# Hybrid encoder block on eight cores: the next tile's norm two slots later in the first FFN, rotary heads ahead of the gate in slot 0, write-backs, stores and key loads moved

## Chip, cores, metric

One Trainium2 chip, all 8 cores, one sequence of the batch on each. No core talks to another. The metric is the device time in microseconds (us) of the slowest core.

## What is computed

```python
def reference(x, positions, ...):          # x: (8, 4096, 1024) f32, one layer
...
    f = swiglu(rms_norm(h, g_ffn1_pre[l]), w_ffn1_gate[l], w_ffn1_up[l], w_ffn1_down[l])
    h = h + 0.5 * rms_norm(f, g_ffn1_post[l])
    m = hybrid_mixer(rms_norm(h, g_mix_pre[l]), positions, ...)   # RG-LRU heads | MLA heads
    h = h + rms_norm(m, g_mix_post[l])
    f = swiglu(rms_norm(h, g_ffn2_pre[l]), w_ffn2_gate[l], w_ffn2_up[l], w_ffn2_down[l])
    h = h + 0.5 * rms_norm(f, g_ffn2_post[l])
...
def swiglu(x, w_gate, w_up, w_down):
    return (jax.nn.silu(x @ w_gate) * (x @ w_up)) @ w_down
```

Width 1024, FFN width 2816, 8 attention heads with 64 plain and 32 rotary dimensions, 4 chunks of recurrence (LRU) channels, attention causal by chunks of 64.

## The kernel before

**Tiles and slots.** A core holds its sequence transposed, features on partitions, and works through 16 tiles `n`: 0 to 7 are the first FFN on the 8 time tiles of 512, 8 to 15 the second FFN on the same. Each tile has 30 slots `s`. In slots 0 to 21 TensorE makes one 128-row block of gate and one of up (16 matmuls of 128x512, line 1209); in slots 22 to 29 one 128-row block of the down product (22 matmuls, line 1224). A slot of gate and up alone is 3.46 us of TensorE.

**What rides beside.** The mixer of time tile `i` is spread over the slots that follow it: `active(n, s)` gives for a slot the pairs `(i, v)` with `v = s` for tile n-1 and `v = 30 + s` for tile n-2, and `first_part(i, v)` on each engine says what is done at step v. Of it the prediction names: the post norm of the FFN and the residual (v 1 to 11, VectorE `finish`, lines 1667 and 1670), the mixer's pre norm (squares on ScalarE at v 5 to 12, line 1327, rstd at v 15, the eight multiplies of `XM` on VectorE at v 16, line 1716), the input projections (v 18 to 23, `project`, line 1234), the eight query heads (v 26 to 29 on TensorE, line 1282), the keys (v 30 to 33, line 1289), and the LRU steps. Rotary of the heads: VectorE makes two products of 32x512 for each head (lines 1756 and 1757) into one of two buffer pairs `QM[h % 2]`, GpSimd adds them (line 915) and stores the head; so head h waits for GpSimd's add of head h-2 (`s_qr`). ScalarE copies the head's other 64 rows (line 1447). A head's PSUM bank is free when both are done (`released`, kind "qp"). Heads 6 and 7 are v 30, that is slot 0 of the tile after. There TensorE, after its gate and up blocks, makes one key block and then `wx` and `wg` of LRU chunk 2, whose banks heads 6 and 7 held.

**Norms.** The next FFN tile's input norm (`next_norm`) is: eight squares on ScalarE (two a slot), four adds on VectorE, one sum on TensorE over the partitions (line 1150), `rstd` on ScalarE (lines 1333 and 1335, Ln and Exp), and `normed`, eight multiplies on VectorE (line 1651). The gate's activation is line 1506 (Silu, tiles 0 to 6) or 1508 (Tanh, from tile 7), its product with up line 1848, or lines 1852 and 1855. ScalarE loads a table when the function's set changes.

**PSUM.** In tiles 1 to 6 gate, up and down blocks take banks 0, 1, 2 in turn, all else banks 3 to 7: `BANK` and `BEFORE` are computed from `unit_order`, so a block waits for the one three before it. Up of slot s waits for the gate's activation of slot s-1, gate of slot s for the product of slot s-2.

**Order on the DMA queues.** Tile 0 reads the f32 weights by GpSimd's queue (line 1053 and 1059, cast to bf16 on the way). SyncE writes them back as bf16 (`store_down` line 760, `store_gate_up` line 756); later tiles read those through a ring of four buffers in SBUF, `load_blocks` (lines 781, 783), each load waiting for the block four before. The down blocks 12 to 15 of tile 0 take over the buffers of blocks 7 to 10, so their loads wait for the write-back of those. SyncE's queue runs in program order, slot by slot: block loads, then `load_input`, `store`, `load_input_again`, `load_h1` (the residual of the mixer's post norm in tiles 7 and 8), `load_residual`. GpSimd's queue carries key, query and weight loads (`load_keys` lines 964 to 968) and the stores of heads, keys and values.

**Attention** runs between the FFN matmuls from tile 7 on; attention `a` = 3 begins in slot 22 of tile 9. `LATE` is tiles 7 and 8.

## Time and profile before

| | us |
|---|---|
| median of 3 runs | 3018.5 |
| lowest, highest of them | 3015.38, 3257.04 |
| the profiled execution | 3018.05 |
| its span, slowest core (4) | 3016.1 |
| spans of the 8 cores | 2989.8 to 3016.1 |
| mean granted TensorE clock of core 4, of all | 0.979, 0.978 to 0.985 |

The span runs from a core's first to its last instruction; the 1.95 us between it and the execution's own time lie outside. All rows below are of core 4. A clock of 0.979 means that TensorE was granted its full 2.4 GHz for most of the span and 1.2 GHz for short stretches.

### The profile page before, as it was taken

How to read it: one execution, taken by the hardware profiler on the slowest of the kernel's cores; microseconds unless marked ns; L12 is line 12 of the kernel's file. 1: busy time of each engine (PE TensorE's matmuls, PEld its weight loads, DVE VectorE, ACT ScalarE, POOL GpSimd, SP SyncE). 2: the span in 40 equal slices, each digit the busy share in tenths (PEclk: the TensorE clock that was granted, in tenths of full speed). 3: DMA queues.
4: the chain of work that ended last, by engine and by line, in shares of the span. 5: the costliest groups of instructions: out<-in, count | busy, mean ns of one | idle time of the engine just before them, and what ended most of it. 6: DMA issues, size and time to landing. Idle time of an engine off the chain costs nothing.

```text
span 3016.1 us, 46889 instructions; the slowest of 8 cores (2989.8 to 3016.1 us)
## 1 busy us (share of the span) xinstructions
PE 2793.8 (93%) x12760; PEld 1270.8 (42%) x12760; DVE 1480.6 (49%) x2427; ACT 1786.3 (59%) x2950; POOL 322.9 (11%) x473
## 2 busy tenths in 40 slices
PE   7899999999999997888889899999999999999997
PEld 3344444444444443333334344444444444444443
DVE  4245556465555658657556625425425314414442
ACT  2235756566666656447468566585685785687321
POOL 1102111020202031032032100000000000000000
PEclk9999999999999999989999999999999999999998
DMA  9996656566666665865764735536326325423664
GB/s 173 216 261 172 181 164 191 168 168 187 175 178 177 187 180 149 184 197 159 182 184 144 246 101 162 179 101 198 124 93 208 108 86 167 127 72 128 193 211 146
DMA packets 180518, 499.66 MB, mean 166 GB/s; under 512 B 24012, under 2 KB 24268, under 8 KB 179192
## 3 DMA queue, kind: packets, MB, share of 16 engines
q1 hardware_dynamic: 153840, 399.62, 43.0%
q0 software_dynamic: 25856, 96.00, 15.5%
q8 instruction: 120, 1.97, 0.3%
q14 instruction: 126, 1.03, 0.1%
q10 hardware_dynamic: 576, 1.05, 0.1%
HBM read 455.70 MB, written 108.27 MB: 187 GB/s over the span
## 4 chain that ended last, share of the span: by engine, by line
PE 67%; DMA 12%; DVE 7%; ACT 6%; issue 5%; POOL 2%; DVEq 0%; ACTq 0%; SPq 0%; POOLq 0%
PE ps L1209 24%; PE ps L1224 17%; PE ps L1180 7%; PE ps L1189 7%; PE ps L1234 6%; PE ps L1307 3%; DMA gu1b<-AR 2%; DMA AR<-gu 2%; DMA AR<-dn 2%; DMA AR<-gu2b 2%; DMA AR<-h 1%; PE ps L1150 1%; DVE AR L1667 1%; PE ps L1282 1%; ACT L1333 1%
## 5 line engine op out<-in xcount | busy, mean ns | idle before, releaser
L1209 PE MATMUL ps<-AR 128*128 128x512 bf16 x5632 | 1362.9, 383 | 88.2 <-DVE AR L1852 34.9
L1209 PEld LDWEIGHTS ps<-AR 128*128 128x128 bf16 x5632 | 549.0, 98 | 746.6 <-issue 139.5
L1224 PE MATMUL ps<-AR 128*128 128x512 bf16 x2816 | 720.2, 381 | 16.4 <-DMA AR<-dn1b 7.3
L1391 ACT ACTIVATE AR<-ps 128x512 bf16<-128x512 f32 (+3 forms) x1152 | 623.1, 566 | 161.0 <-PE ps L1180 119.7
L1180 PE MATMUL ps<-AR 96*128 96x512 bf16 (+4 forms) x1152 | 421.4, 366 | 47.8 <-ACT AR L1391 34.1
L1189 PE MATMUL ps<-AR 128*96 128x512 bf16 (+3 forms) x1152 | 420.9, 365 | 4.9 <-DVE AR L1828 4.5
L1224 PEld LDWEIGHTS ps<-AR 128*128 128x128 bf16 x2816 | 274.7, 98 | 335.8 <-issue 32.5
L1852 DVE SCALAR_TENSOR_TENSOR AR<-AR,ps 128x512 f32<-128x512 f32 x198 | 135.8, 686 | 418.5 <-ACT AR L1508 417.3
L1848 DVE TENSOR_TENSOR AR<-AR,ps 128x512 bf16<-128x512 f32 x154 | 105.4, 686 | 310.7 <-ACT AR L1506 169.2
L1346 ACT ACTIVATE AR<-ps 128x512 f32<-128x512 f32 x192 | 113.9, 593 | 225.4 <-PE ps L1224 115.7
L1508 ACT ACTIVATE AR<-ps 128x512 f32<-128x512 f32 x198 | 117.7, 594 | 217.7 <-PE ps L1209 209.6
L1234 PE MATMUL ps<-AR 128*128 128x512 bf16 x896 | 217.8, 395 | 21.6 <-DVE AR L1757 18.2
L1189 PEld LDWEIGHTS ps<-AR 128*96 128x96 bf16 x1152 | 143.7, 125 | 140.7 <-issue 11.7
L1180 PEld LDWEIGHTS ps<-AR 96*128 96x128 bf16 (+1 forms) x1152 | 111.6, 97 | 205.5 <-issue 82.0
L1506 ACT ACTIVATE AR<-ps 128x512 f32<-128x512 f32 x154 | 91.3, 594 | 179.5 <-PE ps L1209 173.4
L1327 ACT ACTIVATE AR<-AR 128x512 bf16<-128x512 f32 x192 | 115.9, 625 | 124.2 <-DVE AR L1670 115.9
L1855 DVE SCALAR_TENSOR_TENSOR AR<-AR,ps 128x512 bf16<-128x512 f32 x198 | 136.1, 687 | 101.3 <-PE ps L1209 85.5
L1641 DVE TENSOR_TENSOR AR<-AR 128x512 bf16<-128x512 bf16 x208 | 95.6, 461 | 129.3 <-ACT AR L1327 128.9
L1670 DVE TENSOR_TENSOR AR<-AR 128x512 f32<-128x512 f32 x192 | 132.9, 692 | 42.4 <-DVE AR L1667 31.9
L1819 DVE STREAM_TRANSPOSE AR<-ps 32x512 f32<-32x512 f32 x64 | 45.6, 713 | 216.4 <-PE ps L1189 215.0
L1234 PEld LDWEIGHTS ps<-AR 128*128 128x128 bf16 x896 | 90.3, 102 | 140.6 <-issue 45.7
L1327 ACT ACTIVATE AR<-ps 128x512 bf16<-128x512 f32 x232 | 138.1, 595 | 17.8 <-PE ps L1150 17.8
(140 smaller groups left out, 2278.3 us busy)
## 6 DMA issues: line engine op xcount, KB each, us to landing
AR<-gu2b SPq DMA_DIRECT2D x176, 512.0 KB, 4.2
AR<-gu1b SPq DMA_DIRECT2D x132, 512.0 KB, 4.5
AR<-dn2b SPq DMA_DIRECT2D x128, 352.0 KB, 3.0
AR<-dn1b SPq DMA_DIRECT2D x112, 352.0 KB, 3.7
h<-AR SPq DMA_DIRECT2D x128, 256.0 KB, 4.6
AR<-h SPq DMA_DIRECT2D x128, 256.0 KB, 5.0
AR<-xT SPq DMA_DIRECT2D x116, 256.0 KB, 5.5
AR<-woutb SPq DMA_DIRECT2D x32, 512.0 KB, 4.6
```

The source lines that it names most:

```text
L1180: e.matmul(ps[:, qlo:T], lhsT=key(a, h, kc, rows), rhs=query(a, h, rows, qlo), start=True, stop=True).then_inc(s_s, 1)
L1189: e.matmul(ps[0:96, qlo:T], lhsT=values_and_ones(a, kc, h), rhs=pt(a, t)[:, qlo:T], start=kc == 0, stop=kc == nkc - 1).then_inc(s_pv, 1)
L1209: ins = e.matmul(ps, lhsT=Wv[:, o:o + 128], rhs=XN[kc], start=kc == 0, stop=kc == 7)
L1224: ins = e.matmul(ps, lhsT=Wv[:, o:o + 128], rhs=HID[j], start=j == 0, stop=j == 21)
L1234: ins = e.matmul(ps, lhsT=Wv[:, o + 128 * kc:o + 128 * kc + 128], rhs=XM[kc], start=kc == 0, stop=kc == 7)
L1327: e.activation(out=squares(m)[c], in_=src, func=AF.Square).then_inc(s_sql if group(m) else s_sq, 1)
L1346: e.activation(out=dst[c], in_=bank(key), func=AF.Copy)
L1391: e.activation(out=pt(a, t)[:, qlo:T], in_=ps[:, qlo:T], func=AF.Exp, scale=SCALE).then_inc(s_p, 1)
L1508: e.activation(out=SG[J % 2], in_=bank(("g", n, s)), func=AF.Tanh, scale=0.5).then_inc(s_si, 1)
L1670: e.tensor_tensor(out=H, in0=H, in1=res, op=ALU.add).then_inc(s_h, 1)
L1852: e.scalar_tensor_tensor(out=SG[J % 2], in0=SG[J % 2], scalar=1.0, in1=bank(("g", n, s)), op0=ALU.add, op1=ALU.mult).then_inc(s_sg, 1)
L1855: e.scalar_tensor_tensor(out=HID[s], in0=SG[J % 2], scalar=0.5, in1=bank(("u", n, s)), op0=ALU.mult, op1=ALU.mult).then_inc(s_hid, 1)
```

## The change

It moves work and waits; no instruction is added or taken away, but for four waits on SyncE.

1. In tiles 1 to 6 the next tile's norm comes two slots later on every engine: ScalarE's squares in slots 17 to 20 (before 15 to 18), VectorE's adds in 18 to 21 (16 to 19), TensorE's sum after slot 22 (20), ScalarE's rstd in 23 (21), VectorE's eight multiplies in 24 (22). With it SyncE's reload of the residual input (`load_input_again`) goes from slots 23 and 24 to 25 and 26. Tile 0 keeps its places.
2. VectorE does the mixer's `first_part` ahead of the product of gate and up in slot 0 of every tile. Before it did so only in slots with attention. This reaches tiles 2 to 8.
3. In tile 0 SyncE writes back down blocks 0 to 10 as before, then waits until all 38 weight loads have landed, then writes back blocks 11 to 15.
4. In tiles 7 and 8 `load_h1` and the stores of the mixer's result are one slot later, and in tile 7 `load_input_again` too.
5. On GpSimd's queue, for attention 3 to 6, `load_keys(a + 1)` stands behind the wait for half of the scores of `a` and `load_yl(a)`; before it stood ahead of that wait.

```diff
@@ side_units
-    if n < NF - 1 and s == (20 if n < LATE[0] else 23 if n in LATE else 22):
+    if n < NF - 1 and s == (20 if n == 0 else 23 if n in LATE else 22):
         out.append(("ss", "pre", n + 1))
@@ block.sync
-                for k in range(16):
+                for k in range(11):
+                    store_down(k)
+                for k in range(12, 16):
+                    e.wait_ge(d_w0[(22 + k) % 8], 16 * ((22 + k) // 8 + 1))
+                for k in range(11, 16):
                     store_down(k)
...
-                        if n < NT - 1 and 23 <= s < 25:
-                            for c in range(4 * (s - 23), 4 * (s - 23) + 4):
+                        if n < NT - 1 and 25 <= s < 27:
+                            for c in range(4 * (s - 25), 4 * (s - 25) + 4):
                                 load_input_again(n, c)
...
-                                if s in (13, 14):
-                                    for c in range(4 * (s - 13), 4 * (s - 13) + 4):
+                                if s in (14, 15):
+                                    for c in range(4 * (s - 14), 4 * (s - 14) + 4):
                                         load_h1(n, c)
-                                if 19 <= s < 23:
-                                    store("postm", a, 2 * (s - 19))
-                                    store("postm", a, 2 * (s - 19) + 1)
+                                if 20 <= s < 24:
+                                    store("postm", a, 2 * (s - 20))
+                                    store("postm", a, 2 * (s - 20) + 1)
...
@@ block.gpsimd
                 for a in range(3, NT):
-                    if a < NT - 1:
-                        load_keys(a + 1)
                     e.wait_ge(s_s, pairs_before(a) + 16 * (a + 1))
                     load_yl(a)
                     if a < NT - 1:
+                        load_keys(a + 1)
                         e.wait_ge(s_s, pairs_before(a + 1))
@@ block.scalar next_norm
-                        if 15 <= s < 19:
-                            for c in (2 * (s - 15), 2 * (s - 15) + 1):
+                        first = 15 if n == 0 else 17
+                        if first <= s < first + 4:
+                            for c in (2 * (s - first), 2 * (s - first) + 1):
...
-                        if s == 21:
+                        if s == (21 if n == 0 else 23):
@@ block.vector next_norm
-                        if 16 <= s < 20:
-                            add(("pre", n + 1), s - 16)
-                        if s == 22:
+                        first = 16 if n == 0 else 18
+                        if first <= s < first + 4:
+                            add(("pre", n + 1), s - first)
+                        if s == (22 if n == 0 else 24):
                             normed(n + 1, 0, 8)
@@ block.vector
-                        if t1 > t0:
+                        mixers_first = t1 > t0 or s == 0
+                        if mixers_first:
                             for i, v in active(n, s):
                                 first_part(i, v)
...
-                        if t1 == t0:
+                        if not mixers_first:
```

Slot 0 of tile 4 on VectorE before. Line 1641 is the last add of tile 3, 1848 the product of gate and up, 1756 and 1757 the rotary products of heads 6 (ps5) and 7 (ps6), 1765 a copy for the LRU:

```order
L1641 TENSOR_TENSOR AR<-AR 128x512
L1848 TENSOR_TENSOR AR<-AR,ps1 128x512
L1756 TENSOR_TENSOR AR<-ps5,AR 32x512
L1757 TENSOR_TENSOR AR<-ps5,AR 32x512
L1756 TENSOR_TENSOR AR<-ps6,AR 32x512
L1757 TENSOR_TENSOR AR<-ps6,AR 32x512
L1765 COPY AR<-HALO 128x3
L1848 TENSOR_TENSOR AR<-AR,ps0 128x512
```

The same place with the change, where the file's lines are 4 higher:

```order
L1645 TENSOR_TENSOR AR<-AR 128x512
L1760 TENSOR_TENSOR AR<-ps5,AR 32x512
L1761 TENSOR_TENSOR AR<-ps5,AR 32x512
L1760 TENSOR_TENSOR AR<-ps6,AR 32x512
L1761 TENSOR_TENSOR AR<-ps6,AR 32x512
L1769 COPY AR<-HALO 128x3
L1852 TENSOR_TENSOR AR<-AR,ps1 128x512
L1852 TENSOR_TENSOR AR<-AR,ps0 128x512
```

The four rotary products and the copy have gone ahead of the product of gate and up of slot 0.

Slots 15 to 18 of tile 2 on ScalarE before. Line 1506 is the gate's activation of slots 15, 16, 17 and 18, 1333 and 1335 the mixer's rstd, 1490 and 1492 an LRU step, 1327 two squares of the next norm:

```order
L1506 ACTIVATE AR<-ps 128x512
L1333 ACTIVATE AR<-ps 128x512
L1335 ACTIVATE AR<-AR 128x512
L1327 ACTIVATE AR<-AR 128x512 x2
L1506 ACTIVATE AR<-ps 128x512
L1490 ACTIVATE AR<-AR 128x512
L1492 ACTIVATE AR<-AR 128x512
L1327 ACTIVATE AR<-AR 128x512 x2
L1506 ACTIVATE AR<-ps 128x512
L1327 ACTIVATE AR<-AR 128x512 x2
L1506 ACTIVATE AR<-ps 128x512
L1327 ACTIVATE AR<-AR 128x512 x2
```

With the change, where lines are 3 higher:

```order
L1509 ACTIVATE AR<-ps 128x512
L1336 ACTIVATE AR<-ps 128x512
L1338 ACTIVATE AR<-AR 128x512
L1509 ACTIVATE AR<-ps 128x512
L1493 ACTIVATE AR<-AR 128x512
L1495 ACTIVATE AR<-AR 128x512
L1509 ACTIVATE AR<-ps 128x512
L1330 ACTIVATE AR<-AR 128x512 x2
L1509 ACTIVATE AR<-ps 128x512
L1330 ACTIVATE AR<-AR 128x512 x2
```

The squares of slots 15 and 16 are gone from there, those of slots 17 and 18 are now the first two pairs, and the last two pairs stand in slots 19 and 20.

Slots 21 to 25 of tile 3 on VectorE before. Line 1848 is the last product of gate and up, 1641 adds of squares, 1651 the next tile's normalised input, 1765 a copy for the LRU, 1738 and 1739 the rotary key, 1742 the query latent's norm:

```order
L1848 TENSOR_TENSOR AR<-AR,ps0 128x512
L1641 TENSOR_TENSOR AR<-AR 128x512
L1651 SCALAR_TENSOR_TENSOR AR<-AR,VEC 128x512 x8
L1641 TENSOR_TENSOR AR<-AR 128x512
L1765 COPY AR<-HALO 128x3
L1738 TENSOR_TENSOR AR<-ps7,AR 32x512
L1739 TENSOR_TENSOR AR<-ps7,AR 32x512
L1742 TENSOR_TENSOR AR<-AR 128x512 x3
```

With the change:

```order
L1852 TENSOR_TENSOR AR<-AR,ps0 128x512
L1645 TENSOR_TENSOR AR<-AR 128x512 x3
L1769 COPY AR<-HALO 128x3
L1655 SCALAR_TENSOR_TENSOR AR<-AR,VEC 128x512 x8
L1742 TENSOR_TENSOR AR<-ps7,AR 32x512
L1743 TENSOR_TENSOR AR<-ps7,AR 32x512
L1746 TENSOR_TENSOR AR<-AR 128x512 x3
```

The eight multiplies now stand directly ahead of the rotary key.

## Rows read from the trace of the kernel before

**Rows 1.** The page: busy time over the span, and HBM traffic over it.

```profile
PE 2793.8 (93%) x12760; PEld 1270.8 (42%) x12760; DVE 1480.6 (49%) x2427; ACT 1786.3 (59%) x2950; POOL 322.9 (11%) x473
...
HBM read 455.70 MB, written 108.27 MB: 187 GB/s over the span
```

**Rows 2.** TensorE's timeline, slot 0 of tiles 2, 4, 8: start, us, what, [idle before].

```profile
299.67 5.30 PE L1234 MATMUL ps<-AR 128*128 128x512 bf16 x16 [2.37 <-DVE AR L1757]
...
628.94 3.61 PE L1234 MATMUL ps<-AR 128*128 128x512 bf16 x16 [2.37 <-DVE AR L1757]
...
1342.84 6.51 PE L1234 MATMUL ps<-AR 128*128 128x512 bf16 x16 [3.16 <-DVE AR L1757]
```

**Rows 3.** Timelines of ScalarE, VectorE and GpSimd, slot 0 of tile 4.

```profile
626.33 1.06 ACT L1447 ACTIVATE AR<-ps 64x512 bf16<-64x512 f32 x2
...
628.10 0.69 DVE L1757 TENSOR_TENSOR AR<-ps,AR 32x512 f32<-32x512 f32 x1
...
623.57 1.28 POOL L915 TENSOR_TENSOR AR<-AR 32x512 bf16<-32x512 f32 x1
...
625.98 1.29 POOL L915 TENSOR_TENSOR AR<-AR 32x512 bf16<-32x512 f32 x1
```

**Rows 4.** TensorE's timeline, slots 14, 17, 18 of tile 4, slot 18 of tile 6.

```profile
689.18 3.61 PE L1209 MATMUL ps<-AR 128*128 128x512 bf16 x16 [1.74 <-DVE AR L1848]
...
703.14 3.61 PE L1209 MATMUL ps<-AR 128*128 128x512 bf16 x16 [0.84 <-ACT AR L1506]
708.75 1.89 PE L1209 MATMUL ps<-AR 128*128 128x512 bf16 x8 [2.00 <-ACT AR L1506]
...
1034.43 3.35 PE L1209 MATMUL ps<-AR 128*128 128x512 bf16 x8 [2.00 <-ACT AR L1506]
```

**Rows 5.** ScalarE's timeline, slots 16 and 17 of tile 4.

```profile
705.56 1.13 ACT L1327 ACTIVATE AR<-AR 128x512 bf16<-128x512 f32 x2
...
708.01 0.60 ACT L1506 ACTIVATE AR<-ps 128x512 f32<-128x512 f32 x1
```

**Rows 6.** ScalarE, slot 19 of tile 4; all three, slots 22 to 25 of tile 3.

```profile
717.69 0.60 ACT L1506 ACTIVATE AR<-ps 128x512 f32<-128x512 f32 x1 [6.53 <-PE ps L1209]
...
578.26 0.59 ACT L1327 ACTIVATE AR<-ps 128x512 bf16<-128x512 f32 x1
...
572.78 5.39 DVE L1651 SCALAR_TENSOR_TENSOR AR<-AR,VEC 128x512 bf16<-128x512 f32 x8 [2.28 <-ACT AR L1335]
...
584.29 0.69 DVE L1738 TENSOR_TENSOR AR<-ps,AR 32x512 f32<-32x512 f32 x1 [4.84 <-PE ps L1234]
...
589.50 3.62 PE L1234 MATMUL ps<-AR 128*128 128x512 bf16 x16
```

**Rows 7.** TensorE at down blocks 12, 13 of tile 0; DMA queues, 140 to 149.4 us.

```profile
139.70 2.53 PE L1224 MATMUL ps<-AR 128*128 128x512 bf16 x11 [1.45 <-DMA AR<-dn]
144.36 5.04 PE L1224 MATMUL ps<-AR 128*128 128x512 bf16 x22 [2.13 <-DMA AR<-dn]
...
q0 software_dynamic: 418, 1.04, 75.5%
q1 hardware_dynamic: 349, 0.89, 25.1%
```

**Rows 8.** TensorE, slot 23 of tile 7; the DMA issue of 1265.05 us, KB, us to landing.

```profile
1285.61 7.41 PE L1224 MATMUL ps<-AR 128*128 128x512 bf16 x22 [7.25 <-DMA AR<-dn1b]
...
AR<-dn1b SPq DMA_DIRECT2D x1, 352.0 KB, 20.4
```

**Rows 9.** ScalarE's timeline, slot 4 of tile 7: its copy of a key block.

```profile
1140.49 0.60 ACT L1453 ACTIVATE AR<-ps 128x512 bf16<-128x512 f32 x1 [2.21 <-DMA KTd<-AR]
```

**Rows 10.** TensorE, VectorE and GpSimd in slots 18 to 21 of tile 9.

```profile
1733.80 2.98 PE L1209 MATMUL ps<-AR 128*128 128x512 bf16 x8 [4.23 <-DVE AR L1852]
...
1729.90 0.69 DVE L1670 TENSOR_TENSOR AR<-AR 128x512 f32<-128x512 f32 x1 [2.78 <-DMA AR<-h]
...
1718.83 0.71 POOL L964 DMA_DIRECT2D AR<-KTd  x1 [0.61 <-issue]
```

More of the change, by code:

```diff
@@ L852, in _ @@
                             if n in LATE:
-                                if s in (13, 14):
-                                    for c in range(4 * (s - 13), 4 * (s - 13) + 4):
+                                if s in (14, 15):
+                                    for c in range(4 * (s - 14), 4 * (s - 14) + 4):
                                         load_h1(n, c)
-                                if 19 <= s < 23:
-                                    store("postm", a, 2 * (s - 19))
-                                    store("postm", a, 2 * (s - 19) + 1)
-                                if n == NT - 1 and 25 <= s < 27:
-                                    for c in range(4 * (s - 25), 4 * (s - 25) + 4):
+                                if 20 <= s < 24:
+                                    store("postm", a, 2 * (s - 20))
+                                    store("postm", a, 2 * (s - 20) + 1)
+                                if n == NT - 1 and 26 <= s < 28:
+                                    for c in range(4 * (s - 26), 4 * (s - 26) + 4):
                                         load_input_again(n, c)
```

## The prediction

> **What bounds the kernel now.** I read the page first, then TensorE's timeline with its idle stretches, and at each of them the timelines of the engine that it waited for. TensorE is busy for 93% of the span [rows 1], so what the change can win is in the rest: 222 us of idle and the stretches in which TensorE runs at half its clock. In tiles 2 to 6 the same idle returns in each of the five tiles: 2.37 us in slot 0 for a bank that VectorE's rotary product frees [rows 2], then 0.84 and 2.00 us in slots 17 and 18 for the gate's activation on ScalarE [rows 4]. Three more (1.03, 0.45 and 1.74 us, slots 10 to 14) lie ahead of what the change moves; I leave them as they are. The reader is to see that none of the engines is full there: ScalarE itself waits 6.53 us for TensorE one slot after its late activation [rows 6]. It is the place of the work that costs, not its amount.
>
> Half clock shows in the same rows. Sixteen projection matmuls take 3.61 us behind the wait of tile 4 and 5.30 behind that of tile 2 [rows 2]: 1.7 us for a stretch at 1.2 GHz. Seven of the ten waits of 2.37 and 2.00 us are followed by such a stretch, the first at 299.67 [rows 2], the last at 1034.43, where 8 matmuls take 3.35 instead of 1.89 [rows 4]; none of the shorter ones is, not even the 1.74 us ahead of slot 14, with 3.61 for 16 matmuls behind it [rows 4].
>
> **Heads ahead of the gate, tiles 2 to 6.** In tile 4 TensorE could go on at 626.57 and goes on at 628.94 [rows 2], when head 6's second product, begun at 628.10, is done [rows 3]. Put first, head 6 waits for two others. Its buffer pair is free when GpSimd has added head 4, at 623.57 + 1.28 = 624.85; two products of 0.70 end at 626.3. ScalarE's copy of its other rows, which the change leaves behind the gate's activation, is the first of two begun at 626.33 and ends near 626.9 [rows 3]. So TensorE starts near 627.0 and waits 0.45. Head 7 needs GpSimd's add of head 5, 625.98 + 1.29 = 627.27, and ends at 628.7, just as the first projection (1.73) does. I take 1.9 less 0.1 for that, 1.8 us a tile, 9.0 us for five; the ends are 0 and 11.9. The product of gate and up is pushed to 628.7, 2 us later than before; the block that needs its bank is the gate of slot 2, ten us on, so it costs nothing.
>
> **The same in tiles 7 and 8: nothing.** The wait is 3.16 us in both, and behind that of tile 8 the matmuls take 6.51 [rows 2]. But GpSimd spends the next ten us on issuing key loads, adds heads 6 and 7 and stores the keys only then, and ScalarE's next key copy stands at 1140.49 behind such a store, 2.21 us [rows 9]. That store's time does not hang on VectorE's heads; what TensorE gains in slot 0 it gives back in slot 4. I take 0; the other end is 3.16 + 3.16 + 2.9 of clock = 9.2.
>
> **The norm two slots later.** Two squares (1.13) stand ahead of the activation of slot 17 [rows 5] and two more ahead of that of slot 16, on a ScalarE that has no idle between them. Without them slot 16's begins 1.1 us sooner and slot 17's, at 708.01 now, 2.2 sooner. TensorE's up block of slot 18 begins 0.74 after that row's start, at 708.75 [rows 4], and would be ready 2.84 sooner, so 0.6 to 0.9 us of wait is left: 2.1 us a tile, five tiles, 10.5 us; ends 0 and 14.2. The four squares go to slots 19 and 20. There ScalarE idles 6.53 us ahead of slot 19 [rows 6]. The adds on VectorE are 0.42 us each, and one goes from slot 16, where it stood behind the mixer's eight multiplies, to a slot with less. The last three steps change place with work of the mixer: the eight multiplies of `normed`, 5.39 us at 572.78 in tile 3, now stand directly ahead of the rotary key at 584.29 [rows 6]. In slot 23 rstd stands behind ScalarE's evacuation that ends at 578.85 [rows 6]; with a table load of 1.28 (the price of each in ScalarE's timeline) and Ln and Exp, 1.3 together, it ends at 581.4, the multiplies end at 586.9 and the rotary key at 588.2. TensorE needs its bank for the second projection of the pair at 589.50, that is at 591.2 [rows 6]: 3 us of slack. The same slack is left for the bank of the sum. The reload of the residual input is eight DMAs of 256 KB, issued two slots later and used in slot 4 of the next tile, over 40 us on. Cost 0. In tile 1, which has no wait of this kind, nothing.
>
> **Clock.** If the waits of 2.37 and 2.00 shrink to 0.5 and 0.7, they are shorter than all those behind which the clock fell here. Seven stretches of 1.7 us: 11.9 us; the ends are 0 and 11.9.
>
> **Tile 0.** The loads of down blocks 12 and 13 arrive late by 1.45 and 2.13 us. Between 140 and 149.4 us the loads (queue q0) have 75.5% of the DMA engines' time and the write-backs (q1) 25.1% [rows 7]. The five that move are of that second share, apart from the first one, which runs beside block 12. A quarter off the 10 us from the issue of the loads of 13 to 15 to their landing is 2.5 us. I take 2.7; the ends are 0 and the whole of the waits from block 12 on, 3.7. What is hidden: tile 1's write-backs start later by up to 1.8 MB, yet TensorE reads none of them before slot 19, some 60 us on. The Trainium skill ("DMA: Bandwidth & Descriptors", Queues, rings and completion order) says that each DMA engine takes turns between the queues that have work. By that rule alone a load beside a store would run at half speed and the waits would go altogether, 3.7 instead of 2.7; the shares in the rows are three to one, so the trace agrees with the turns but not with equal ones.
>
> **Tiles 7 and 8, DMA.** In slot 23 of tile 7 TensorE waits 7.25 us for a down block of 352 KB that took 20.4 us to land [rows 8]; its 22 matmuls then take 7.41 us. Ahead of it in SyncE's queue stand two pairs of stores, after the change one; GpSimd's weight load and two conversions, which hold it up most, stay. 0.5 MB at the 187 GB/s of the whole span [rows 1] is 2.7 us, an estimate. I take 2.0; the ends are 0 and 7.25 + 2.5 of clock. `load_h1` a slot later: those loads stand behind the late weight blocks, not ahead. 0.
>
> **Keys in tile 9.** GpSimd issues the key load of attention 4 at 1718.83, and in it VectorE waits 2.78 us for a residual (and 0.77 for the next), with TensorE's 4.23 us behind it; its 8 matmuls take 2.98 [rows 10]. After the change that load (1.4 MB) comes near 1800, where neither waits. 3.5 of wait and 0.5 of clock: 4.0; the ends are 0 and 5.3. For attentions 5 and 6 nothing is late before, nor after.
>
> **The sum.** 9.0 + 10.5 + 11.9 + 2.7 + 2.0 + 4.0 = 40.1 us off the profiled execution's 3018.05 (span 3016.1 and 1.95 around it) is 2978. That core is the slowest of eight and has seven of the half-clock stretches; after the change another may be, so I add 2: 2980. The median of the runs, 3018.5, is the profiled time within 0.5 us. Lowest: all terms at their upper end, 11.9 + 9.2 + 14.2 + 11.9 + 3.7 + 9.8 + 5.3 = 66, 2952. Highest without a new wait: heads and norm at their values, nothing of the clock and the DMAs, 2999; all at 0, 3018.
>
> **The rivals.**
> A, the forecast: waits and half clock go; 2980. 50%.
> B, the waits go, the clock does not follow, or its low stretches turn up at the next wait. For: three of ten waits had none, so it hangs on more than the wait. Against: no wait of 1.74 or less is followed by one. 2980 + 11.9 = 2992. 20%.
> C, ScalarE stays the bound and the squares make slots 19 and 20 late. For: it has projections, squares and a table switch there. Against: 6.53 us of idle ahead of slot 19 [rows 6]. Without the norm's 10.5 and its four clock stretches (6.8), 2997. 12%.
> D, tiles 7 and 8 keep their 9.2 us and the down block comes in time: 2980 - 9.2 - 5.3 = 2965. 12%.
> E, slower. The new place of rstd and `normed` has 3 us of slack before TensorE waits for the rotary key's bank, in six tiles. If rstd came two slots (13 us) later than I have it, each tile would wait 10: 3018 - 40 + 60 = 3038. It decides from 3 us and turns the sign at about 10. Against: rstd needs only the sum, which TensorE ends 5 us before. 3%.
> F, the heads put first wait for GpSimd and hold up the gate, so that neither gains: minus heads and their clock stretches and C's loss, 3010. 3%.
>
> **Range and chances.** 2960 to 3003 takes in A to C and most of D and leaves out some 2 in 10. Faster by over 2%, below 2958: 6%, the lower end of D. Slower by over 2%, above 3078: 2%, a worse E. Within 2%, about what a measurement of this kernel can tell from no change: 92%.
>
> **What would show it.** Steps right: slot 0 of tiles 2 to 6 with a wait of 0.4 to 0.7 us whose releaser is ScalarE's head copy; 0.6 to 0.9 us in slot 18 and none in slot 17; no long matmul rows behind them; a mean clock of core 4 near 0.983 instead of 0.979; at the blocks 12 and 13 of tile 0 together under 1.5 us; no DMA wait of VectorE in slots 18 to 21 of tile 9; slot 4 of tile 7 still waiting for the key store, longer than before. Wrong: a new wait behind line 1739's or the sum's bank in slots 23 and 24, waits of ScalarE in slots 19 and 20, or tiles 2 to 6 of the same length as now (about 164 us each in tiles 2 and 3).

## The result and the profile after

| | before | changed |
|---|---|---|
| median of 8 runs, us | 3018.01 | 2977.56 |
| lowest of them | 3013.71 | 2969.57 |
| ratio | | 0.9862, interval 0.9849 to 0.9876 |
| mean span of the 8 cores in the profiled execution | 3004.6 | 2964.5 |
| spans of the cores | 2989.8 to 3016.1 | 2952.9 to 2975.3 |

The change takes 1.38% off, 40.5 us between the medians. In some executions the cores of one die have a lower clock throughout: the medians here and below hold such executions, the ratios don't, and from a trace of one the other die alone is read.

The first view is the list of cores of the changed kernel: span and mean granted clock.

```profile
core 0: 2975.3 us, clock 0.985
...
core 4: 2972.9 us, clock 0.983
```

Core 4, the slowest before, is 43.2 us shorter, and core 0 is the slowest now. All rows below are of core 4. Where a mean over the cores stands, it is worked out from the traces of all eight: a tile lasts from its first gate matmul to that of the next.

| tile | 0 | 1 | 2 to 6 | 7 | 8 | 9 | 10 to 14 |
|---|---|---|---|---|---|---|---|
| before, us | 129.1 | 141.3 | 816.0 | 220.5 | 238.7 | 232.2 | 1068.0 |
| changed | 128.5 | 140.5 | 787.7 | 221.8 | 233.3 | 227.2 | 1066.2 |

28 of the 40 us in the mean of the cores come from tiles 2 to 6, 10 from tiles 8 and 9. Slot 0 of tile 4 in the timelines of TensorE, VectorE, ScalarE and GpSimd (start us, length, what, in brackets the idle time before it and what ended it):

```profile
612.07 3.64 PE L1237 MATMUL ps<-AR 128*128 128x512 bf16 x16 [0.59 <-ACT AR L1450]
```

```profile
609.86 0.69 DVE L1760 TENSOR_TENSOR AR<-ps,AR 32x512 f32<-32x512 f32 x1 [2.18 <-POOL AR L919]
610.56 0.70 DVE L1761 TENSOR_TENSOR AR<-ps,AR 32x512 f32<-32x512 f32 x1
...
614.64 0.69 DVE L1852 TENSOR_TENSOR AR<-AR,ps 128x512 bf16<-128x512 f32 x1
```

```profile
611.24 1.06 ACT L1450 ACTIVATE AR<-ps 64x512 bf16<-64x512 f32 x2
```

```profile
608.48 1.28 POOL L919 TENSOR_TENSOR AR<-AR 32x512 bf16<-32x512 f32 x1
```

This is the chain: GpSimd's add of head 4 ends at 609.76, VectorE's products follow at once and end at 611.26, ScalarE's copy of the head, begun at 611.24, ends last, and TensorE's wait of 2.37 us [rows 2] is one of 0.59 that this copy ends. The product of gate and up has moved to 614.64 and nobody waits for it.

Slots 14 to 18 of tile 4, TensorE and then ScalarE:

```profile
672.34 3.61 PE L1212 MATMUL ps<-AR 128*128 128x512 bf16 x16 [1.73 <-DVE AR L1852]
...
676.66 12.25 PE L1212 MATMUL ps<-AR 128*128 128x512 bf16 x56
689.83 1.89 PE L1212 MATMUL ps<-AR 128*128 128x512 bf16 x8 [0.93 <-ACT AR L1509]
```

```profile
684.52 0.60 ACT L1509 ACTIVATE AR<-ps 128x512 f32<-128x512 f32 x1
685.13 1.28 ACT L1493 ACT_TABLE_LOAD   x1
686.43 0.63 ACT L1493 ACTIVATE AR<-AR 128x512 f32<-128x512 f32 x1
687.15 0.63 ACT L1495 ACTIVATE AR<-AR 128x512 f32<-128x512 f32 x1
687.80 1.28 ACT L1509 ACT_TABLE_LOAD   x1
689.09 0.60 ACT L1509 ACTIVATE AR<-ps 128x512 f32<-128x512 f32 x1
...
698.78 0.60 ACT L1509 ACTIVATE AR<-ps 128x512 f32<-128x512 f32 x1 [6.53 <-PE ps L1212]
```

Slot 17 has no wait left, slot 18 has 0.93 where [rows 4] have 2.00. What stands ahead of its activation now is the LRU step with two table loads, 3.96 us from 685.13 to 689.09; no square is among it. Each table switch costs 1.31 us there, from the end of one activation to the start of the next. The Trainium skill ("ScalarE: Activation LUTs", What ACT_TABLE_LOAD costs) gives a load of some 1283 ns and a drain of some 1380 ns for every switch; these rows have the load, 1.28 us, and no such drain.

The rotary key and `normed` in tile 3, on VectorE:

```profile
566.55 5.39 DVE L1655 SCALAR_TENSOR_TENSOR AR<-AR,VEC 128x512 bf16<-128x512 f32 x8 [2.19 <-ACT AR L1338]
571.97 0.69 DVE L1742 TENSOR_TENSOR AR<-ps,AR 32x512 f32<-32x512 f32 x1
572.67 0.69 DVE L1743 TENSOR_TENSOR AR<-ps,AR 32x512 f32<-32x512 f32 x1
```

```profile
574.40 3.62 PE L1237 MATMUL ps<-AR 128*128 128x512 bf16 x16
```

The products end at 573.36; TensorE's 16 projection matmuls begin at 574.40 without a wait and need the bank for their second half, at 576.1. So 2.8 us of slack are left.

Tile 0: the one wait at the last down blocks, the queues from 140 to 147.5 us (packets, MB, share), the load of block 15 with its us to landing, and GpSimd's issue of block 12's load:

```profile
142.54 9.66 PE L1227 MATMUL ps<-AR 128*128 128x512 bf16 x44 [2.61 <-DMA AR<-dn]
...
q0 software_dynamic: 499, 1.23, 92.8%
...
AR<-dn POOLq DMA_DIRECT2D x1, 352.0 KB, 7.7
...
135.87 0.53 POOL L1063 DMA_DIRECT2D AR<-dn  x1 [9.15 <-DMA dn1b<-AR]
```

The loads do have the engines nearly to themselves, and block 15's took 7.7 us instead of 11.4. But on core 4 the whole wait of the last four blocks now stands at block 12, whose load waits for a write-back (the last row).

Tile 7, TensorE in slots 0, 3 and 4, then the down blocks:

```profile
1084.58 3.64 PE L1237 MATMUL ps<-AR 128*128 128x512 bf16 x16 [0.59 <-ACT AR L1450]
...
1099.39 0.38 PE L1183 MATMUL ps<-AR 100*128 100x512 bf16 x1 [1.24 <-DMA AR<-QTd]
...
1103.89 0.27 PE L1183 MATMUL ps<-AR 100*128 100x256 bf16 x1 [1.80 <-ACT AR L1456]
...
1251.65 7.72 PE L1227 MATMUL ps<-AR 128*128 128x512 bf16 x22 [8.18 <-DMA AR<-dn1b]
...
1301.84 4.16 PE L1227 MATMUL ps<-AR 128*128 128x512 bf16 x11 [3.50 <-DMA AR<-dn1b]
```

ScalarE's key copy, which ends TensorE's wait of 1.80 us, waits itself for a store of keys:

```profile
1103.15 0.60 ACT L1456 ACTIVATE AR<-ps 128x512 bf16<-128x512 f32 x1 [4.18 <-DMA KTd<-AR]
```

The 3.16 us of slot 0 are 0.59, and 3.04 us are waited in slots 3 and 4 for query loads and for the key copy that stands behind a store, where it was 0.54 before: 2.6 us less and 2.5 more. TensorE waits 8.18 us for the late down block of slot 23 where [rows 8] have 7.25, and a second wait, 3.50 in slot 29, is new.

### The profile page after: what moved, and what is told of

It reads as the page before. It is cut to its first block, busy times and chain, and to the rows that moved or that the text cites. A ratio compares the mean times of both kernels' runs of the same rounds, so it can differ in the third digit from the quotient of the medians.

```text
span 2975.3 us, 46639 instructions; the slowest of 8 cores (2952.9 to 2975.3 us)
## 1 busy us (share of the span) xinstructions
PE 2760.2 (93%) x12506; PEld 1266.4 (43%) x12760; DVE 1484.5 (50%) x2427; ACT 1787.0 (60%) x2950; POOL 325.7 (11%) x473
## 3 DMA queue, kind: packets, MB, share of 16 engines
q14 instruction: 126, 1.03, 0.1%
## 4 chain that ended last, share of the span: by engine, by line
PE 71%; DMA 8%; DVE 7%; issue 6%; ACT 5%; POOL 1%; DVEq 0%; ACTq 0%; SPq 0%; POOLq 0%
PE ps L1212 27%; PE ps L1227 17%; PE ps L1183 8%; PE ps L1192 7%; PE ps L1237 6%; PE ps L1310 3%; DMA AR<-gu 2%; DMA AR<-dn 2%; PE ps L1153 1%; DVE AR L1671 1%; DMA AR<-dn1b 1%; PE ps L1285 1%; DVE AR L1856 1%; ACT L1336 1%; DVE AR L1674 1%
## 5 line engine op out<-in xcount | busy, mean ns | idle before, releaser
L1212 PE MATMUL ps<-AR 128*128 128x512 bf16 x5500 | 1338.3, 381 | 79.8 <-DVE AR L1856 33.7
L1212 PEld LDWEIGHTS ps<-AR 128*128 128x128 bf16 x5632 | 547.9, 98 | 726.4 <-issue 114.4
L1227 PE MATMUL ps<-AR 128*128 128x512 bf16 x2738 | 709.4, 383 | 24.7 <-DMA AR<-dn1b 12.6
L1227 PEld LDWEIGHTS ps<-AR 128*128 128x128 bf16 x2816 | 275.4, 98 | 343.5 <-issue 42.1
L1349 ACT ACTIVATE AR<-ps 128x512 f32<-128x512 f32 x192 | 113.8, 593 | 232.1 <-PE ps L1227 121.1
L1237 PE MATMUL ps<-AR 128*128 128x512 bf16 x872 | 204.1, 379 | 8.4 <-ACT AR L1450 4.2
L1509 ACT ACTIVATE AR<-ps 128x512 f32<-128x512 f32 x154 | 91.3, 594 | 149.4 <-PE ps L1212 144.3
L1671 DVE SCALAR_TENSOR_TENSOR AR<-AR,GP 128x512 f32<-128x512 f32 x192 | 143.2, 746 | 4.5 <-ACT AR L1338 4.1
```

Source lines behind the costliest of these rows:

```text
L1212: ins = e.matmul(ps, lhsT=Wv[:, o:o + 128], rhs=XN[kc], start=kc == 0, stop=kc == 7)
L1227: ins = e.matmul(ps, lhsT=Wv[:, o:o + 128], rhs=HID[j], start=j == 0, stop=j == 21)
L1237: ins = e.matmul(ps, lhsT=Wv[:, o + 128 * kc:o + 128 * kc + 128], rhs=XM[kc], start=kc == 0, stop=kc == 7)
L1671: e.scalar_tensor_tensor(out=H, in0=H, scalar=GP[:, g:g + 1], in1=RS, op0=ALU.mult, op1=ALU.mult).then_inc(s_fn, 1)
```

## The experiments

Line numbers in rows are those of each kernel's own file. "Undone" is the changed kernel without a part, "alone" the kernel before with one part.

### Parts alone: the norm, the heads

`norm_alone` is the kernel before with part 1, `heads_alone` with part 2; the edits are those pieces of the diff shown ahead.

> Before plus part 1 alone (next norm and the reload two slots later in tiles 1 to 6). My theory (each wait with its own half-clock stretch): in tiles 2 to 6 the waits of slots 17 and 18 (0.84 + 2.00) become one of 0.9, the 2.37 of slot 0 stays, the half-clock stretches behind slot 18 go (4 of 7 on core 4) and those behind slot 0 stay: 3018 - 10 - 7 = 3001 us, tiles 2 to 6 about 160 us each. Rival (the clock falls at the next long wait, whichever is left): as many stretches as before, now all in slot 0, 3008 us, tiles about 161.4. Rival (the squares only move the trouble): new waits of TensorE in slots 19 to 24, 3018 us.

> Before plus part 2 alone (VectorE's mixer part first in slot 0). My theory as in the prediction: tiles 2 to 6 lose 1.8 us each in slot 0, where 0.6 is left behind ScalarE's head copy, and the half-clock stretches behind slot 0 (3 of 7 on core 4): 3018 - 9 - 5 = 3004 us; tiles 7 and 8 unchanged. Rival (tiles 7 and 8 gain too): 3.2 us of wait in each and up to 3 us of clock in tile 8, 2996 us. Rival (the clock falls at the wait that is left, slot 18's 2.00): 3009 us, with more stretches behind slot 18 than before.

| | ratio, interval | tiles 2 to 6, us | half-clock stretches in them, 8 cores |
|---|---|---|---|
| before | | 816.0 | 47 |
| norm_alone | 0.9940, 0.9920 to 0.9960 | 801.9 | 25 |
| heads_alone | 0.9935, 0.9915 to 0.9955 | 801.4 | 16 |
| changed | 0.9862, 0.9849 to 0.9876 | 787.7 | 0 |

Medians 3004.13 and 3004.04. The norm takes 14.1 us off these tiles, the heads 14.6, both together 28.3. The times add up, but in the clock that is in part chance, as shown below. In the first kernel the waits of slots 17 and 18 are one of 0.93 and slot 0 is as before:

```profile
464.56 5.30 PE L1234 MATMUL ps<-AR 128*128 128x512 bf16 x16 [2.37 <-DVE AR L1758]
...
544.00 1.89 PE L1209 MATMUL ps<-AR 128*128 128x512 bf16 x8 [0.93 <-ACT AR L1506]
```

In the second it is the other way round, and the low clock stands behind slot 18 (8 matmuls in 2.90 us for 1.89, the next 24 in 6.06 for 5.34):

```profile
695.56 2.90 PE L1209 MATMUL ps<-AR 128*128 128x512 bf16 x8 [2.00 <-ACT AR L1506]
698.25 6.06 PE L1234 MATMUL ps<-AR 128*128 128x512 bf16 x24
```

I put each stretch to the last wait ahead of it, over all cores. Before, 32 are behind the 40 waits of 2.0 to 2.2 us and 15 behind the 40 of 2.37. With the norm alone 25 are behind the 40 of 2.37, with the heads alone 16 behind the 40 of 2.0 to 2.3. None of these kernels has one behind its 40 waits of 1.73 in slot 14. So in these kernels each stretch stands behind a wait of 2 us or more, and with both waits gone all stretches are. Of the rivals, the one that has all of them turn up at the wait that is left falls. But neither kernel kept the stretches of its untouched wait as they were, which was my theory. With the norm alone 15 of 40 behind slot 0 became 25, which takes some 2 us of the gain back; with the heads alone 32 of 40 behind slot 18 became 16, which adds some 3 us to it. What decides it isn't shown.

### Half of the shift

```diff
-    if n < NF - 1 and s == (20 if n == 0 else 23 if n in LATE else 22):
+    if n < NF - 1 and s == (20 if n == 0 else 23 if n in LATE else 21):
...
-                        first = 15 if n == 0 else 17
+                        first = 15 if n == 0 else 16
```

and all else of part 1 a slot sooner too.

> The changed kernel with the norm of tiles 1 to 6 one slot later instead of two (squares in slots 16 to 19, and so on). ScalarE then has one pair of squares (1.13 us) ahead of the gate's activation of slot 17, and none ahead of that of slot 16. My theory: each pair of squares delays by its own 1.1 us; slot 17 has no wait, slot 18 waits 2.0 instead of 0.93, tiles 2 to 6 are 1.1 us longer each. For the clock: if the low stretch needs only one wait of 2.0, it comes back behind slot 18 in about 16 of 40 cases, as in the kernel with the heads alone: tiles 1.8 us longer, 2987 us. Rival for the clock: it needs the 0.84 of slot 17 close ahead of the 2.0; then no stretch, 2983 us. Rival for the squares: the second pair alone is what delays, or neither (the LRU's table loads do), and slot 18 stays at 0.93: 2978 us.

```profile
533.53 1.13 ACT L1330 ACTIVATE AR<-AR 128x512 bf16<-128x512 f32 x2
534.68 1.28 ACT L1509 ACT_TABLE_LOAD   x1
535.98 0.60 ACT L1509 ACTIVATE AR<-ps 128x512 f32<-128x512 f32 x1
```

```profile
536.72 1.89 PE L1212 MATMUL ps<-AR 128*128 128x512 bf16 x7 [1.96 <-ACT AR L1509]
```

One pair of squares ahead of the activation gives 1.96 instead of 0.93: 1.03 of wait for 1.13 of work, so each pair delays by its own length. 23 stretches are back, all behind these 40 waits of 2 us: the 0.84 of slot 17 isn't needed for them, and that rival falls. Tiles 2 to 6 are 10.4 us longer than in the changed kernel on the same chip (5.2 of wait, 23 stretches of 1.7 over 8 cores 4.9). The time is far above both forecasts, 3009.57, ratio 0.9968 (0.9954 to 0.9981). That is my edit's own doing: the `else` of the first line also holds for tiles 9 to 14, where the adds stayed. There the sum now waits for VectorE's last add, 1.4 us in each of tiles 9 to 13 and 6.1 in tile 14 in the mean of the cores; those tiles together are 19 us longer. Without these 19 the time would be some 2990, near the forecast of 2987; that is an estimate, not a run.

```profile
2114.36 1.02 PE L1153 MATMUL ps<-AR,ONES 128*128 128x512 bf16 x4 [1.39 <-DVE AR L1645]
```

### The heads in tiles 7 and 8

```diff
-                        mixers_first = t1 > t0 or s == 0
+                        mixers_first = t1 > t0 or (s == 0 and n not in LATE)
```

> The changed kernel with part 2 kept out of tiles 7 and 8. By the prediction's term of 0 for these two tiles: the 3.16 us of slot 0 are back in both, slot 4 of each is shorter by as much, and the time stays at 2978 us. Rival (the heads are a gain in tile 8, and in tile 7 too): tile 8 is 5 us longer than in the changed kernel, tile 7 up to 3 longer, 2983 to 2986 us.

Ratio 0.9856 (0.9830 to 0.9881), which can't be told from the changed kernel's. By tiles (mean of the cores) tile 7 is 0.5 us longer and tile 8 2.8. In tile 7 the 3.16 are back and the 1.4 and 1.7 for queries and the key copy are gone: a wait exchanged for a wait, as forecast. In tile 8 some of it is kept, half of what the rival asked for: its 236.1 us stand against 232.1 to 233.9 in the changed kernel, its second run and the three variants that leave parts 2 and 4 and the conversions as they are.

### Key loads, down blocks of tile 0, the late moves

Three kernels undo parts 5, 3 and 4 by the reverse of the diff; `parts_1_2_5` undoes 3 and 4 together.

> The changed kernel with part 5 undone (key load ahead of the wait for half of the scores again). By the prediction's term: VectorE waits for a residual in slots 18 to 21 of tile 9, TensorE's wait of 4.2 us behind it is back, and tile 9 is 4 us longer than in the changed kernel: 2982 us, tile 9 about 231 us in the mean of the cores. Rival (the tile got shorter for another reason, the shifted norm or the heads): tile 9 stays at 227 us, 2978 us. Rival (the load, now late, is waited for by attention 4 in the changed kernel): undone is faster, below 2976 us.

> The changed kernel with part 3 undone (down blocks 11 to 15 of tile 0 written back in turn). By the prediction's term of 2.7 us: tile 0 is 2.7 us longer in the mean of the cores, 2980 us. Rival, from the trace of the changed kernel (the loads of 13 to 15 do land sooner, but block 12's load is issued only when block 7 is written back, which part 3 does not touch, and TensorE now waits 1.7 to 3.5 us there): tile 0 is the same within 1 us, 2978 us, with the wait split over blocks 12 and 13.

> The changed kernel with part 4 undone (load_h1, stores of the mixer's result and the reload of tile 7 a slot sooner, as before). By the prediction's term the late down block of tile 7 waits 2 us longer: 2980 us. Rival (the part costs time: the reload in slot 26 pushes the down loads behind it, which shows as the new wait of 3.5 to 5.4 us in slot 28 of tile 7): that wait is gone and the time is 2973 us. Rival (neither, the blocks are late from GpSimd's transfers alone): both waits stay as in the changed kernel within 1 us, 2978 us.

> The changed kernel with parts 3 and 4 both undone. If parts 3 and 4 are worth what the prediction gave them (2.7 and 2.0): 4.7 us above changed_again. Rival, from the runs with one of them undone (each the same as the changed kernel within its interval): within 2 us of changed_again in the mean of the cores' spans, with the waits of tile 0's down blocks between 5 and 7 us and those for tile 7's between 7 and 8.5.

`keys_undone`: median 2986.65, ratio 0.9864 (0.9804 to 0.9923); tile 9 lasts 233.8 us instead of 227.2, the largest effect of a single part outside tiles 2 to 6. VectorE waits for the residual that the key load delays, and TensorE waits for VectorE:

```profile
1694.69 0.69 DVE L1675 TENSOR_TENSOR AR<-AR 128x512 f32<-128x512 f32 x1 [3.08 <-DMA AR<-h]
```

```profile
1698.52 3.57 PE L1213 MATMUL ps<-AR 128*128 128x512 bf16 x8 [4.40 <-DVE AR L1857]
```

In the mean of the cores 3.5 of the 6.7 us are wait (20.4 in the tile instead of 16.9). The half-clock time of the tile rises as well, by what would cost 4.3 us if TensorE worked all through it (8.1 instead of 3.8); it worked in what costs 3.2, which is the rest. The size of this clock part varies: 5.5 to 9.8 in the four kernels with the key load ahead, 3.4 to 5.1 in the others.

`tile0_undone`: median 2982.23, ratio 0.9847 (0.9789 to 0.9905). TensorE's waits of 0.5 us and more for down blocks of tile 0, in the mean of the cores: 6.3, 7.2, 6.8, 7.1 and 7.5 us in the five kernels with the old order, and 5.7, 6.0, 7.1, 6.8, 6.1, 6.9, 6.8 and 6.8 in eight with the new one: 7.0 against 6.5. The tile itself is 3.1 us longer in `tile0_undone` than in the changed kernel, which by itself would bear out the theory; but it lasts 129.1 to 131.6 us in the five kernels and 128.5 to 130.3 in the eight, in the mean 130.6 and 129.6. So part 3 is worth 0.5 us in these waits and about 1 in the tile. With either order the load of block 12 is issued when block 7's write-back has landed, on core 4 at 133.87 before and 135.87 after the change:

```profile
133.87 0.53 POOL L1059 DMA_DIRECT2D AR<-dn  x1 [8.92 <-DMA dn1b<-AR]
```

Core 4 misled me here. In the mean of the cores 2.4 of the 3.0 us at blocks 12 to 15 stood at block 12 before the change already, and 2.5 of 2.5 after it; part 3 takes away only what blocks 13 to 15 waited.

`late_undone`: 2980.25, ratio 0.9861 (0.9842 to 0.9881). The waits for the down blocks of tile 7 are 7.3 us against 7.7, so part 4 doesn't shorten them; the tile is 1.3 us shorter without it. Two effects are in this sum. In the five kernels without part 4 the block of slot 23 is waited for 6.4 to 7.3 us in the mean of the cores and no later one at all; in the six with part 4 and the old conversions it is 5.4 to 6.2, and on four of the eight cores of each a block of slot 29 is late, 1.6 to 2.3 us in the mean. So the rival was right that this second wait comes from part 4, though the time didn't fall with it. SyncE's queue of the changed kernel (core 4) shows a likely way: the last down block is issued behind the reload that part 4 moved, 11.5 us ahead of its landing. No run moves the reload alone.

```profile
1286.52 3.63 SPq L719 DMA_DIRECT2D AR<-xT  x4
1290.25 0.60 SPq L783 DMA_DIRECT2D AR<-dn1b  x1
```

In `late_undone` the same load is out before 1283, 6.8 us or more ahead of slot 29's block instead of 5.6, and that block runs through:

```profile
1276.58 6.36 SPq L783 DMA_DIRECT2D AR<-dn1b  x3
...
1289.72 4.91 PE L1227 MATMUL ps<-AR 128*128 128x512 bf16 x22
```

But tile 8 is 4.3 longer, with 4.6 us of wait for queries instead of 2.2 and 2 us more of half clock:

```profile
1318.32 0.58 PE L1183 MATMUL ps<-AR 96*128 96x512 bf16 x1 [4.55 <-DMA AR<-QTd]
```

GpSimd issues sixteen loads in slot 0 of tile 8, ahead of those queries; from the first issue to the first query's it takes 10 us in either kernel (1302.37 to 1312.36, and 1308.45 to 1318.22). TensorE waits for the late down blocks, or, where those come sooner, for the queries: 6.5 + 0.5 us before the change, 6.8 + 5.1 with the heads alone, 7.3 + 4.6 here, 7.8 + 2.2 with all parts. So it is part 2 that lets the queries be late and part 4 that hides some of it.

`parts_1_2_5`, beside the changed kernel run again on its chip:

> The changed kernel itself, timed on the chip of the three others of this call, so that they have it beside them: 2978 us, ratio 0.986, and in the trace tiles 2 to 6 of 157.5 us each without a half-clock stretch on any core.

| | us, the runs compared | mean of spans in them | ratio, interval |
|---|---|---|---|
| changed_again | 2978.67 to 2980.13 | 2965.1 to 2967.3 | 0.9868, 0.9852 to 0.9883 |
| parts_1_2_5 | 2981.36, 2982.44 | 2971.1, 2973.3 | 0.9876, 0.9858 to 0.9895 |

The intervals overlap. Tiles 2 to 6 of `changed_again` last 787.9 us without a half-clock stretch, as forecast. The mean of the spans is 6 us higher without the two parts, the slowest core 2 to 3. By tiles of the profiled executions: tile 0 +1.3, tile 7 -1.6, tile 8 +5.3. So parts 3 and 4 together are worth about what I gave them, but hardly any of it where I put it. Two runs are few; I take the sign from it, not the size.

### The conversions of tiles 7 and 8

The late blocks of tile 7 land beside GpSimd's conversions of the second FFN's weights. All edits are of one line.

```diff
-CONVERT = [(n, s) for n in range(2, NT) for s in (2, 9, 20, 25, 28)] + [(NT, s) for s in (6, 10, 14, 18)]
+CONVERT = [(n, s) for n in range(2, NT - 1) for s in (2, 6, 10, 20, 25, 28)] + [(NT, s) for s in (6, 10, 14, 18)]
```

That is `conv_early`. `conv_all_early` has

```diff
+CONVERT = [(n, s) for n in range(2, NT - 1) for s in (2, 6, 10, 14, 20, 24, 28)][:34]
```

and `converted_apart` the same with slots 2, 5, 9, 16, 19, 22, 28.

> The changed kernel with tile 7's five weight conversions (f32 to bf16 by GpSimd's queue) placed in tiles 2 to 6, one more in each; the four of tile 8 stay. Theory (the late down blocks of tile 7 are held up by the two conversions that land beside them): the waits of TensorE for the dn1b blocks, 7.7 us in the mean of the cores, fall below 2, with 2 us of clock: 2970 us, tile 7 about 214 us. Rival (the weight loads and stores hold them up as much): 3 to 4 us left, 2974 us. Rival (the conversions are paid for where they go): tiles 2 to 6 get over 1 us longer each, 2975 to 2985 us.

> The changed kernel with all 34 conversions in tiles 2 to 6, seven a tile, none in tiles 7 and 8. Theory: besides the dn1b waits of tile 7, tile 8's waits for gu2b blocks (5.0 us in the mean), woutb (0.4) and queries (2.2) shrink to under half: 2965 us, tile 7 about 214 and tile 8 about 229 us. Rival (tile 8's late blocks come from the latent weights' reload and the key loads): tile 8 as in the changed kernel, 233 us, and 2970 us. Rival (paid for in tiles 2 to 6): 2975 us or more.

> The changed kernel with all weight conversions in tiles 2 to 6, in slots 2, 5, 9, 16, 19, 22, 28, that is off slots 10 to 14, where with slots 2, 6, 10, 14, 20, 24, 28 tile 6 was 3.9 us longer (three conversions beside the eight input loads and the gate-up blocks). Theory: tiles 7 and 8 keep the gain of 13.0 and 2.9 us, tile 6 pays under 1 us: mean of the spans 12 to 15 us below changed_again, 2964 us. Rival (what tile 6 pays is the sum of the bytes, wherever they stand): tile 6 or another tile is 3 to 4 us longer and the time is that of the first placing, 2967 us.

| | median, us | ratio, interval | tiles 2 to 5, us | 6 | 7 | 8 |
|---|---|---|---|---|---|---|
| changed_again | 2979.55 | 0.9868, 0.9852 to 0.9883 | 629.9 | 157.9 | 221.8 | 233.1 |
| conv_early | 2971.96 | 0.9810, 0.9761 to 0.9860 | | | | |
| conv_all_early | 2967.33 | 0.9793, 0.9735 to 0.9851 | 631.6 | 161.7 | 208.8 | 230.4 |
| converted_apart | 2984.34 | 0.9884, 0.9870 to 0.9898 | 646.0 | 165.3 | 209.0 | 230.1 |

Cores 0 to 3 of `conv_early` have tile 7 at 209.6 us and tile 8 at 238.1, with 4.6 to 5.6 of wait for queries, against 223.2 and 232.2 on the same four cores of `changed_again`. So the theory of the cause holds: without the conversions no down block of tile 7 is waited for, in this kernel and in the two that follow.

```profile
1244.32 4.91 PE L1227 MATMUL ps<-AR 128*128 128x512 bf16 x22
```

That is the block of slot 23 in `conv_all_early`, which waited 8.18 in the changed kernel. It brings 13 us, of which tile 8 takes 5.9 back while its own conversions stay; when they go too, tile 8 is 2.7 us shorter than in `changed_again`. There the waits for the gate and up weights fall from 4.6 to 0.8 us, as forecast, but those for queries rise from 2.3 to 4.8 where they were to be halved. Tile 6 pays 3.8. `conv_all_early` is the fastest here: its interval overlaps the changed kernel's, but the runs behind its ratio (2962.93 to 2968.01) all lie below those of that kernel (2969.57 to 2977.85), and the mean span of its profiled execution is 2955.3 us against 2964.5.

`converted_apart` was to save the 3.8 and lost 16 us in tiles 2 to 5 and 7.4 in tile 6. Both theories of it fall. The cause is in the order of GpSimd's queue, in slot 8 of tile 3 (GpSimd, then ScalarE, then TensorE):

```profile
492.43 0.51 POOL L902 DMA_DIRECT2D gu2b<-gu  x1
492.93 1.09 POOL L930 DMA_DIRECT2D Vd<-AR  x2
```

```profile
499.67 0.60 ACT L1462 ACTIVATE AR<-ps 128x512 bf16<-128x512 f32 x1 [3.77 <-DMA Vd<-AR]
...
504.49 0.60 ACT L1509 ACTIVATE AR<-ps 128x512 f32<-128x512 f32 x1
```

```profile
505.23 3.61 PE L1212 MATMUL ps<-AR 128*128 128x512 bf16 x15 [2.74 <-ACT AR L1509]
510.85 1.62 PE L1212 MATMUL ps<-AR 128*128 128x512 bf16 x4 [2.00 <-ACT AR L1509]
```

The conversion of slot 5 now goes out just ahead of the first two stores of the values, which take 6.7 us to land instead of the 2.2 of the changed kernel. ScalarE can't copy the next values before, and the gate's activation stands behind that copy. It is so on every core: ScalarE's wait for these stores is 3.5 to 4.2 us in each of tiles 2 to 5 and 7.4 in tile 6, in the mean, and none in tiles 2 to 5 of `changed_again`. TensorE's waits are some 3 us a tile longer in tiles 2 to 5, and 27 half-clock stretches stand in tiles 2 to 6 of the eight cores. The 3.8 us of tile 6 in `conv_all_early` have the same look, with 3.6 us of ScalarE's wait for these stores. In `changed_again` the third and fourth stores of the values take 4 to 7 us without a conversion just ahead, and ScalarE does not wait for them, so what counts is who waits for the small transfer. The Trainium skill ("DMA: Bandwidth & Descriptors", Issuing engines are not separate DMA queues) says that transfers of all issuing engines run on the same 16 DMA engines and interleave. In these rows both transfers are GpSimd's own; for two engines the trace agrees in tile 0, where block 15's load by GpSimd took 11.4 us beside SyncE's write-backs and 7.7 without them.

## Why the prediction was right, and where it wasn't

The forecast was 2980 us, the median is 2977.56. The steps that make up most of it, heads, norm and clock in tiles 2 to 6, were right in mechanism and size; of the smaller ones most missed, and that the sum still came out is luck. Step by step:

**Heads, tiles 2 to 6.** 1.8 us a tile forecast, 2.37 - 0.59 = 1.78 measured, with the releaser that was named. `heads_alone` shows it alone.

**Norm.** 2.1 forecast, 0.84 + 2.00 - 0.93 = 1.91 measured; what is left stands behind the LRU's step with its two table loads, and no run takes that away. The 3 us of slack for the rotary key were 2.8, and no wait for it or the sum came up. Rival C, that ScalarE's squares only move the trouble, has no row for it: ScalarE still idles 6.53 us in slot 19, and TensorE waits for nothing in slots 19 and 20 of these tiles. The half shift shows that a pair of squares costs its length where it stands ahead of a tight activation.

**Clock.** All seven stretches of core 4 are gone, and all 47 of the eight cores: 11.9 us forecast, 11.9 on core 4, 10.0 in the mean. Rival B falls: no stretch is left in these tiles. The two parts alone show a weak form of it, 10 stretches more behind the wait that was left with the norm alone, and the contrary with the heads alone.

**Tile 0.** Missed: 2.7 forecast, 0.5 measured in the waits and about 1 in the tile. I took the loads of 12 to 15 as one stretch that goes faster by the share of the write-backs. They did, but block 12's load has to wait for block 7's write-back, which no step of part 3 touches, and most of the wait is at that block. The step that failed is to price a wait by the speed of the transfers without asking when the first of them may start. The share was misread as well: 75.5% and 25.1% [rows 7] are shares of time, while the same rows have 418 packets and 1.04 MB against 349 and 0.89, so in packets and bytes the turns were nearly equal, and the prediction was wrong to say they weren't. Block 15's load got faster by a third, not a quarter.

**Tile 7's down block.** Missed, with the sign: 2.0 forecast to go, and on core 4 0.9 was added with a new wait of 3.50; in the mean of the cores the waits went from 6.5 to 7.8 us. The wait of slot 23 is some 1 us shorter in the kernels with part 4; the conversions are most of it, as the prediction said in passing, and `conv_all_early` shows it. The step that failed is the reload of tile 7, which I gave no price of its own: moved a slot, it goes out just ahead of the last down block, and with part 4 that block is late on half of the cores. What part 4 is worth it is worth in tile 8, by an exchange with the wait for queries that I didn't see.

**Heads in tiles 7 and 8.** For tile 7 right: given back in slots 3 and 4, and undoing it makes the tile 0.5 us longer. For tile 8 0 was too low, it is 2.8. The argument was made from tile 7's rows and carried over.

**Keys.** 4.0 forecast, with 5.3 as the upper end; undoing the part costs 6.7 in tile 9, above that end. The wait was right (3.5), the clock mis-sized: I had 0.5 us from one row of 8 matmuls, it is 3.2 over the tile. From before to changed the tile lost 5.0.

The sum came out because these misses cancel: against the forecast tile 0 and the down blocks are some 2 and 3.3 us short, tile 8 and the keys 2.8 and 2.7 over. The 2 us added for another core than 4 were right in kind: core 0 is the slowest now, by 2.4 us.

## What to carry to other kernels

When an engine in order holds up another in the same place in every tile, look at what stands ahead of that one instruction and move it to where the same engine idles; the gain is the wait, and with it the half clock that stood behind it. Before pricing a late transfer by bandwidth, ask when it may be issued and what its queue sent just before: here nine conversions moved to earlier tiles, with the others spread anew among them, made the kernel 10 us faster, and another spread over the same tiles 5 us slower. Where several waits lie in a row behind one serial queue, the removal of one shows up as the next; count the stretch, not the wait.

## What the runs showed of the hardware

Waits of TensorE of 2.0 to 2.4 us in a stream that is otherwise full were followed by 3.4 us at 1.2 GHz in 15 to 32 of 40 cases, those of 1.73 us in none of 40, in each of the kernels counted above. I had counted the places on one core only; they fall differently on every core, so the time of the slowest core hangs on it: 3 to 7 stretches a core before, 5 to 12 us.

In tile 9 a wait of 3.5 us in the mean came with 3.2 us lost to half clock. What a wait costs can be nearly twice its length.
